# Ranks by expert number, two rank arrays added inside the last expert, and the slot count read behind the last work

### Which function is being tuned?

```python
logits = (x @ w_router) + b_router
top_v, top_e = lax.top_k(logits, 4)          # 4 of 32 experts per token
gates = jax.nn.softmax(top_v, axis=-1)
# for each chosen expert e of a token:
gu = xe @ w_gu[e] + b_gu[e]
gate = jnp.minimum(gu[:, :1024], 7.0)
up = jnp.clip(gu[:, 1024:], -7.0, 7.0)
act = (up + 1.0) * gate * jax.nn.sigmoid(1.702 * gate)
y[token] += (act @ w_down[e] + b_down[e]) * gate_of_token
y_out = rms_norm(x + y, g_final)
```

### Which lines change?

A token's rank for an expert was the place of that expert in the top-4 order. Now it is the number of the token's chosen experts with a smaller number, a running sum over the 32 experts in five shifted adds. So `y_k[0]` is complete after expert 28, `y_k[1]` after 29, `y_k[2]` after 30, and only `y_k[3]` has places of expert 31. The ranks are counted in one piece behind the index rows of the second expert, not in three pieces. SyncE loads array 0 as soon as the down projection of expert 30 is through, 1 and 2 behind the first and second weights of expert 31 and the scatters that complete them, and 3 last. VectorE adds array 0 and half of array 1 ahead of the three rounds of the last expert. On all five engines the count is read just ahead of the branch that uses it.

```diff
             def ranks_load():
+                sp.wait_ge(scat[0], (NE // 2) * 16)
+                sp.wait_ge(S["down_done"], (NE - 1) * 2)
+                rank_load(0)
                 sp.dma_start(ys[:, TOPE, :], x1_tail...)
                 sp.wait_ge(scat[1], (NE // 2) * 16)
+                sp.wait_ge(S["gu_free"], (NE - 1) * 3 + 1)
+                rank_load(1)
                 sp.wait_ge(scat[0], (NE // 2 + 1) * 16)
+                sp.wait_ge(S["gu_free"], (NE - 1) * 3 + 2)
+                rank_load(2)
                 sp.wait_ge(S["zeroed"], 16)
-                sp.wait_ge(S["down_done"], (NE - 1) * 2)
-                rank_load(0)
                 for k in range(TOPE):
                     sample_load(k)
-                for k in range(1, TOPE):
-                    sp.wait_ge(S["gu_free"], (NE - 1) * 3 + k)
-                    rank_load(k)
+                sp.wait_ge(S["gu_free"], NE * 3)
+                rank_load(3)
                 samples_back(1)
...
             down(NE - 2, 0, (6, 2), ((NE // 2) * 16, (NE // 2 + 1) * 16))
             last_up()
             last_down()
+            pe.wait_ge(S["cnt_ready"], 1)
+            most = pe.value_load(cnt_i[0:1, 0:1], min_val=0, max_val=NQ)
             with pe.If(CAP < most):
...
-            def choice_ranks(t0, t1):
-                L(dve.scalar_tensor_tensor(out=rt_eg[:, t0:t1, 1, :], in0=rt_eq[:, t0:t1, 2, :], scalar=2.0, ...))
-                L(dve.scalar_tensor_tensor(out=gx[:, t0:t1, 0:NE, 6], in0=rt_eq[:, t0:t1, 3, :], scalar=3.0, ...))
+            def choice_ranks():
+                x, y = rt_eg[:, :, 1, :], rt_eg[:, :, 2, :]
+                L(dve.memset(rt_eg[:, :, 1:3, :], 0.0))
+                L(dve.tensor_copy(x[:, :, 1:NE], rt_m[:, :, 0:NE - 1]))
+                for shift in (1, 2, 4, 8, 16):
+                    dst = gx[:, :, 0:NE, 6] if shift == 16 else y
+                    dve.tensor_copy(dst[:, :, 0:shift], x[:, :, 0:shift])
+                    L(dve.tensor_tensor(dst[:, :, shift:NE], x[:, :, shift:NE], x[:, :, 0:NE - shift], ALU.add))
+                    x, y = y, x
...
-            dve.wait_ge(S["cnt_ready"], 1)
-            most = dve.value_load(cnt_i[0:1, 0:1], min_val=0, max_val=NQ)
             widen(NE - 1)
             last_rows()
             dve.wait_ge(S["y_ready"], NE - 1)
             spread_gates(slots(1)[:, 3:6], 1)
             free_scatter(0, 1, NE // 2 - 1, True)
             keep(1, slots(1)[:, 6:7])
+            add_rank(0, 0)
+            add_rank(1, 0, (0, 1))
             group(NE - 1, 0, 1)
             group(NE - 1, 1, 1)
             group(NE - 1, 2, 1)
-            add_rank(0, 0)
+            add_rank(1, 0, (2, 3))
+            add_rank(2, 0)
             add_samples(0)
-            for k in range(1, TOPE):
-                add_rank(k, 0)
+            add_rank(3, 0)
+            dve.wait_ge(S["cnt_ready"], 1)
+            most = dve.value_load(cnt_i[0:1, 0:1], min_val=0, max_val=NQ)
             with dve.If(CAP < most):
```

More of the change, by code:

```diff
@@ L609, in ranks_load_again @@
                 samples_back(2)
+            ranks_load()
             sp.wait_ge(S["cnt_ready"], 1)
             most = sp.value_load(cnt_i[0:1, 0:1], min_val=0, max_val=NQ)
-            ranks_load()
             with sp.If(CAP < most):
@@ L787, in _ @@
             steps(0)
+            last_rows()
             po.wait_ge(S["cnt_ready"], 1)
             most = po.value_load(cnt_i[0:1, 0:1], min_val=0, max_val=NQ)
-            last_rows()
             with po.If(CAP < most):
@@ L994, in _ @@
             steps(0, True)
-            act.wait_ge(S["cnt_ready"], 1)
-            most = act.value_load(cnt_i[0:1, 0:1], min_val=0, max_val=NQ)
             y_out(0, NE - 2, 0, NE // 2 - 1, True)
@@ L999, in _ @@
             y_kept(1)
+            act.wait_ge(S["cnt_ready"], 1)
+            most = act.value_load(cnt_i[0:1, 0:1], min_val=0, max_val=NQ)
             with act.If(CAP < most):
@@ L1560, in _ @@
             steps(0, True)
-            pe.wait_ge(S["cnt_ready"], 1)
-            most = pe.value_load(cnt_i[0:1, 0:1], min_val=0, max_val=NQ)
             down(NE - 2, 0, (6, 2), ((NE // 2) * 16, (NE // 2 + 1) * 16))
@@ L1855, in _ @@
                     add_before(m)
-                if o == 3:
-                    choice_ranks(0, 1)
-                    choice_ranks(4, 5)
             dve.wait_ge(S["rank_ready"], 1)
@@ L1876, in gates @@
                 add_before(NTILE - 1)
-                choice_ranks(1, 4)
                 slot_rows(2, 1, bank(FIRST_AT[1], 3, 400))
+                choice_ranks()
                 dve.wait_ge(S["sel_ready"], 2)
@@ L2019, in add_samples, with add_rank @@
                     dve.tensor_tensor(ys[:, 0, :], ys[:, 0, :], ys[:, k + 1, :], ALU.add).then_inc(S["ys_step"], 1)
-            def add_rank(k, again):
+            def add_rank(k, again, tiles=(0, 1, 2, 3)):
                 if k < 3:
                     dve.wait_ge(yk_full[k], 16 * (again + 1))
-                for m, t in enumerate(FIN_ORDER[1:]):
+                for m in tiles:
+                    t = FIN_ORDER[1 + m]
                     if k == 3:
```

### What did one profiled run look like?

The page is one execution under the profiler, slowest core; times in us unless marked ns, Lnnn a source line. Parts: engine busy times, 40 slices in busy tenths (PEclk is TensorE's granted clock), DMA queues, the critical chain, the costliest instruction groups (busy, mean ns, idle before and its releaser), DMA issues.

```text
span 1567.0 us, 33032 instructions
## 1 busy us (share of the span) xinstructions
PE 1535.2 (98%) x13237; PEld 720.6 (46%) x13237; DVE 792.5 (51%) x2042; ACT 259.8 (17%) x540; POOL 189.7 (12%) x266
## 2 busy tenths in 40 slices
PE   9999999999999999999999999999999999999995
PEld 7677487777755633333333333333333333333332
DVE  5349737704532654554455445544554455445528
ACT  2310030005401111111111111111111111111113
POOL 3633410014200000000000000000000000000000
PEclk9999999999999999999999999999999999999998
DMA  6455755723081679999999999999999999999995
GB/s 245 160 168 180 255 181 173 240 97 128 22 357 41 228 298 424 427 425 427 423 407 416 424 418 414 423 419 418 408 420 425 424 414 416 418 420 416 424 377 200
DMA packets 74494, 509.27 MB, mean 325 GB/s; under 512 B 15450, under 2 KB 15898, under 8 KB 49202
## 3 DMA queue, kind: packets, MB, share of 16 engines
q1 hardware_dynamic: 62298, 489.15, 77.2%
q0 software_dynamic: 12128, 19.23, 3.5%
HBM read 501.31 MB, written 23.68 MB: 335 GB/s over the span
## 4 chain that ended last, share of the span: by engine, by line
PE 94%; DVE 2%; issue 1%; ACT 1%; POOL 1%; DMA 1%; SPq 0%; DVEq 0%; POOLq 0%; ACTq 0%
PE PS L1434 42%; PE PS L1037 17%; PE PS L1440 14%; PE PS L1446 7%; PE PS L1345 4%; PE PS L1088 2%; PE PS L1153 2%; PE PS L1139 1%; PE PS L1203 1%; PE PS L1102 1%; DVE weight_ring L2029 1%; POOL weight_ring L717 1%; PE PS L1389 1%; PE PS L1248 1%; PE PS L1331 0%
## 5 line engine op out<-in xcount | busy, mean ns | idle before, releaser
L1434 PE MATMUL PS<-weight_ring,region_experts 128*32 128x512 f32 x5424 | 588.1, 592 | 0.9 <-ACT region_experts L941 0.9
L1434 PEld LDWEIGHTS PS<-weight_ring,region_experts 128*32 128x32 f32 x5424 | 177.4, 110 | 397.4 <-issue 393.6
L1940 DVE STREAM_TRANSPOSE region_experts<-region_x 32x256 f32<-32x256 f32 x372 | 161.8, 435 | 350.1 <-DMA region_x<-h_rows,idx_i 345.4
L1037 PE MATMUL PS<-region_x,region_w 128*128 128x260 f32 (+1 forms) x928 | 209.4, 385 | 1.0 <-DVE region_x L1722 1.0
L1037 PEld LDWEIGHTS PS<-region_x,region_w 128*128 128x128 f32 x928 | 175.2, 190 | 33.1 <-issue 4.6
L947 ACT ACTIVATE region_experts<-region_experts 128x256 f32<-128x256 f32 x96 | 40.0, 417 | 680.4 <-DVE region_experts L1951 680.4
L749 POOL DMA_INDIRECT region_x<-h_rows,idx_i x32 | 32.7, 1020 | 786.3 <-DVE idx_i L1926 687.5
L1440 PE MATMUL PS<-weight_ring,act_turned 128*32 128x512 f32 x992 | 112.5, 594 | 0.0
L1440 PE MATMUL PS<-weight_ring,region_x 128*32 128x512 f32 x992 | 112.5, 593 | 0.0
L1949 DVE TENSOR_TENSOR region_experts<-PS,region_w 128x512 f32<-128x512 f32 x96 | 64.0, 666 | 89.6 <-PE PS L1434 89.6
L1434 PE MATMUL PS<-ring_more,region_experts 128*32 128x512 f32 x720 | 80.0, 592 | 0.0
(11 more groups left out here) (295 smaller groups left out, 1280.0 us busy)
## 6 DMA issues: line engine op xcount, KB each, us to landing
weight_ring<-w_gu SPq DMA_DIRECT2D x113, 2048.0 KB, 11.7
weight_ring<-w_down SPq DMA_DIRECT2D x62, 2048.0 KB, 11.8
ring_more<-w_gu SPq DMA_DIRECT2D x15, 2048.0 KB, 15.8
region_w<-w_mt SPq DMA_DIRECT2D x33, 512.0 KB, 4.5
weight_ring<-cache_kT SPq DMA_DIRECT2D x64, 256.0 KB, 4.1
weight_ring<-cache_v SPq DMA_DIRECT2D x64, 256.0 KB, 3.9
weight_ring<-y_k SPq DMA_DIRECT2D x3, 2048.0 KB, 12.2
weight_ring<-w_out SPq DMA_DIRECT2D x2, 2048.0 KB, 10.4
```

The costliest lines, as they stand in the source:

```text
L1037: mm = pe.matmul(PB[j % 2][:, a, 0:width], lhs(k), rhs(k)[:, width * a:width * a + width], start=(k == 0), stop=(k == nk - 1))
L1434: mm = pe.matmul(bank(g)[GRP * q:GRP * q + GRP], hTe[u][:, k, GRP * g:GRP * g + GRP], w[:, k % 2, SEG * q:SEG * q + SEG], start=(k == 0), ...
L1940: ins = dve.transpose(hTe[u][32 * q:32 * q + 32, :, GRP * g:GRP * g + GRP], rows[GRP * g:GRP * g + GRP, :, 32 * q:32 * q + 32])
```

### How fast was the old version?

| what | value |
|---|---|
| time, median of 3 runs | 1570.39 us (1568.65 to 1573.18) |
| the profiled execution's own time | 1568.71 us |
| its span in the profile | 1567.0 us |
| TensorE (PE) busy | 1535.2 us, 98% |
| VectorE (DVE) busy | 792.5 us, 51% |
| ScalarE (ACT) busy | 259.8 us, 17% |
| first weights of the experts' products | from 531.29 us |
| last expert's up projection on TensorE | 1507.70 to 1528.51 us |
| VectorE's adds of the rank arrays | from 1531.50 us |

### What was expected?

VectorE was taken as the limit at the end. TensorE's 7 us delay plus perhaps 1 us for the count, less 3 absorbed, gave about 5 us net: 1576 us, range 1571 to 1581.

### Faster or slower?

Change in run time: +0.33%.

The changed kernel took 1577.47 us (median of 8 runs, 1572.90 to 1579.08) against 1571.35 us before (8 runs, 1568.65 to 1573.56): ratio 1.0033, 95% interval 1.002 to 1.0046. It is slower by about 5 us by the ratio and by 6.1 us by the medians. The profiled execution took 1577.9 us, its span is 1576.2 us.

A forecast was written before the change was run, and what follows sets the result against it.

The forecast's parts named there:

- the early adds: Last expert, VectorE: six adds run from 1522 to about 1529 us and hold up the first round, ready at 1521.7.
- The landings: Array loads behind the last weight load, which lands near 1517.3 us: first array near 1522, second 1527.
- VectorE gains nothing: End of the kernel: VectorE ends its sums where it ended before, near 1550.6 us.
- TensorE's loss: Last down projection: waits for VectorE's second round and moves from 1528.30 to about 1535 us, 7 us later.
- The half-clock restart: TensorE after 7 idle us: a restart at half speed would add 1 to 3 us.
- The gap ahead of the first final product: TensorE between last down projection and first final product: 5.44 us, plus perhaps 1 us for reading the count.
- What is absorbed: First final product: VectorE took it some 3 us after it was ready, so 3 of 8 us are absorbed.
- The counting of the ranks: Behind the first gathers: the prefix sum lengthens VectorE's work by about 2.5 us, off the path.
- The way out that the prediction gave: Before the first final product: 5.44 us shrink to about 2 as rank transfers end earlier; time stays near 1571 us.

### Why was the prediction right?

It forecast 1576 us (1571 to 1581), slower by about 5 us net, and 1577.47 us was measured, ratio 1.0033 (1.002 to 1.0046).

The main cause was named rightly: the early adds. They wait for arrays that land later than the last expert's first round is ready, and so hold up TensorE's last down projection by 8.43 us. With only these six adds put back behind the last expert's three rounds, and everything else of the change kept, the kernel took 1570.39 us, the time of before (1571.14 us beside it); with four of the six early it took 1573.11 us, between the two, but not clear of the time of before (ratio 1.0008, 0.9995 to 1.0021). VectorE works in order: the Trainium skill, "PSUM — Partial Sum Buffer", section "Engine vs sequencer instructions", calls its queue strictly first in, first out, and the trace agrees, as the first round, ready near 1526.4 us, began at 1535.44, behind six adds before which VectorE had stood idle for 15.23 us until their data came.

- *The landings.* The prediction put the first array behind the backlog of weights, landing 14.3 us after the last expert's first product, and the second 19.3 us after it. Measured: 15.6 and 20.8 us. The order was right; the array needed 5.8 us behind the last weight load and not the 4.7 that lie between the forecast landings.
- *VectorE gains nothing.* The forecast was that its sums end where they ended before. They ended 1.2 us later (44.11 against 42.93 us behind the first product), about the 1.3 us by which the first array landed later than forecast.
- *TensorE's loss.* Forecast 7 us for the last down projection, measured 8.43; the excess of 1.4 us is again about the lateness of the landings.
- *The half-clock restart* was forecast as 1 to 3 us, outside the sum. It cost 1.94 us in the profile of the change (5.58 against 3.64 us for 32 products) and 2.86 us in that of the kernel with the count read early. The Trainium skill, "TensorE: Matmul & The Clock Gate", section "Part 1: The HAM clock gate", says that an idle TensorE falls back to 1.2 GHz until it has been busy again; the granted clock of 0.65 behind the 8.23 us of waiting agrees, and with no such wait before them, in the kernel before, the same products ran at a granted clock of 1.00.
- *The gap ahead of the first final product* was the mis-sized term: forecast as 5.44 us plus perhaps 1 us for the read of the count, measured 3.59 us. With the count read early again it was 3.47 us, so the read adds nothing there. It was 5.44 and 5.46 us in the two kernels that load the arrays late, and 3.13 to 3.59 us in the four that load them early. That the ending transfers are the reason fits this, but no run tests it. In the two late-loading kernels the DMA engines still moved 401 and 369 GB/s until 1541.0 and 1543.0 us, inside the gap, and the first final product began 3.3 and 3.5 us behind that; the cause stays open. The first final product came 8.52 us later, where about 8 had been forecast, but by another sum: 8.43 us for the down projection and 1.94 us for the clock, less 1.85 us for the shorter gap. That these errors nearly cancel is luck.
- *What is absorbed.* About 3 us were forecast to vanish in VectorE's former lateness. Between the start of the first final product (8.52 us later) and VectorE's taking it (4.22 us later) 4.3 us vanished, but 1.55 of them because the product itself ran faster, 1.88 us at a granted clock of 1.00 and not 3.43 at 0.53; the prediction had no such term. The other 2.75 us are the former lateness, so this term was right. Before, the finished product waited for VectorE; after, VectorE waited 2.97 us for it. In the end the last expert and the final sum take 4.54 us longer, close to the 5 us forecast; with the adds put back they take 0.01 us longer.
- *The counting of the ranks* was placed off the path. With the new ranks alone in the kernel before the time was 1570.63 us, ratio 0.9999 (0.9987 to 1.001).

The way out that the prediction gave, a gap shrunk to 2 us, came halfway (3.59 us) and was eaten by the later landings and the restart.

### What carries over to other kernels?

Idle time of an in-order engine is room only for work whose data are there: look up when the transfer will land behind all that is queued ahead of it, not when it can be issued. Work that waits for a DMA must not stand ahead of work that another engine needs, since the engine's wait is then handed on; here VectorE's idle time ahead of its work was not filled, it grew from 11.52 to 15.23 us, and TensorE stood idle for 8.23 us more. Loading earlier did no harm here (1570.39 us with the adds put back), but it is worth nothing where the consumer's own work, and not the landing, sets the end.

### What did the runs show of the hardware?

A wait of about 2 us was followed by full clock in some runs and by a stretch partly at half clock in others: behind the same 2.06 us, the first 32 products of expert 30's down projection took 3.64 us in four profiles and 5.34 us in two (the changed kernel and the one with four early adds, at a granted clock of 0.67 and 0.68; it was 1.00 before the change).

The first final product shows the same. Behind gaps of 5.44 and 5.46 us (the kernel before and the one with the ranks alone) the granted clock over it was 0.53 and 0.55; behind 3.13, 3.24 and 3.59 us it was 1.00; but behind 3.47 us, with the count read early, it was 0.58. So the length of a wait alone did not tell what clock followed.

The experts' first product started between 531.28 us (adds put back) and 534.26 us (changed kernel) although both have the same code up to there. Over the 35 runs of the kernel before the time went from 1568.20 us, at a mean granted clock of 0.993, to 1576.29 us, at 0.988. Such scatter is as large as the differences between neighbouring variants, so the traces were read from the last expert's first product on, and the times as medians of 8 to 35 runs.
